# Seams between the stages of a flow-matching backbone, worked token chunk by token chunk

## The diff under test

The three norms at the seams `even_out`/`ffn`, `ffn`/`rg_lru` and `rg_out`/`ffn` become a `Seam`. The last output products of a stage run chunk by chunk; a chunk's squares are summed, inverted and spread between the products of the next chunk, and the first two to four channel tiles of the first chunk are modulated before the stage ends. The squares of the last two channel tiles (the last one in `rg_out`) are no longer added up first but go into the token sums as parts of their own. The next stage's first products run chunk by chunk, both weights of the pair in turn, and the last chunk's sums and spread lie inside them. The spare products at these seams are gone, and the last group of `ffn` 0 no longer uses the joined form of the context products. In `even_in` the last two filter tiles of a pass come one channel tile earlier, ahead of a VectorE row sum, the context butterfly runs before the latent one with a signal of its own, and the two context spectra come before the seven latent ones.

```diff
-def spare_ahead(k, e, ph):
-
-    e.wait_ge(k.acc_free[0], ph.a0 + ph.uses + 1)
-    spare(k, e, SPARE_AHEAD)
...
-    def tensor(self, k, e):
-        if k.sqs:
-            e.wait_ge(k.ss_done, k.sqs)
-        self.stats(k, e)
-        self.spread(k, e)
-        spare(k, e, SPARE_BEHIND)
...
+class Seam:
...
+    def stats(self, k, e, c, parts):
+        c0, m = self.chunks[c]
+        for j in range(m // P):
+            for n, part in enumerate(parts):
+                mm = e.matmul(k.bank[:, 6, c0 // P + j:c0 // P + j + 1], part[:, j * P:(j + 1) * P], k.ones[:, 0:1],
+                              start=(n == 0), stop=(n == len(parts) - 1))
+        mm.then_inc(k.stat_full, 1)
+    def spread(self, k, e, c):
+        c0, m = self.chunks[c]
+        e.wait_ge(k.rstd_ready, self.base + c + 1)
+        if c:
+            e.wait_ge(k.rr_ready, self.spreads + c)
+        for j in range(m // P):
+            mm = e.matmul(k.bank[:, 7, j * P:(j + 1) * P], k.rstd[:, c0 // P + j:c0 // P + j + 1].to_broadcast([P, P]),
+                          k.ident[:, :], start=True, stop=True)
+        mm.then_inc(k.bc_full, 1)
...
+    def scaled(self, k, e, q):
+        c, kk, who, cols, xr = self.where(q)
+        if kk == 0:
+            e.wait_ge(k.rr_ready, self.spreads + c + 1)
+        if q >= 2:
+            e.wait_ge(k.h_ready, self.h_base + q - 1)
+        e.scalar_tensor_tensor(out=xr, in0=k.x[:, kk, cols], scalar=k.coef_a(self.n, who, kk), in1=self.rr[:, cols],
+                               op0=ALU.mult, op1=ALU.mult).then_inc(k.xr_ready, 1)
...
+    def products(self, k, e, pair, use, tokens, parts):
+        rest = len(self.chunks) - 1
+        weights = ((self.first_hi, self.first_lo), (k.w_hi[1], k.w_lo[1]))
+        for c, (c0, m) in enumerate(self.chunks):
+            for s in range(2):
+                if c == 0:
+                    e.wait_ge(k.split_lo[s], pair + 1)
+                    e.wait_ge(k.acc_free[s], use + 1)
+                if c0 + m > tokens[s]:
+                    continue
+                high, low = weights[s]
+                for kk in range(KT):
+                    q = c * KT + kk
+                    if s == 0:
+                        e.wait_ge(k.hi_ready, self.h_base + q + 1)
+                    for n, (w, x) in enumerate(((high, self.hi), (low, self.hi), (high, self.lo))):
+                        if s == 0 and n == 2:
+                            e.wait_ge(k.h_ready, self.h_base + q + 1)
+                        mm = e.matmul(k.acc[s][:, c0:c0 + m], w[:, kk * P:(kk + 1) * P], x[:, kk, self.cols(c)],
+                                      start=(kk == 0 and n == 0), stop=(kk == KT - 1 and n == 2))
+                    if kk == KT - 1 and c0 + m == tokens[s]:
+                        mm.then_inc(k.acc_full[s], 1)
+                    if (c, s, kk) == (0, 0, 0):
+                        self.stats(k, e, rest, parts)
+                    if (c, s, kk) == (0, 0, 5):
+                        self.spread(k, e, rest)
+    def scalar_rest(self, k, e, done):
+        rest = len(self.chunks) - 1
+        for q in range(done, len(self.chunks) * KT):
+            self.high(k, e, q)
+            if q == done:
+                self.root(k, e, rest)
+            if q == 5:
+                self.copy(k, e, rest)
+    def vector_rest(self, k, e, done):
+        rest, count = len(self.chunks) - 1, len(self.chunks) * KT
+        for q in range(done, count):
+            edge = q > done and q % KT == 0
+            if edge:
+                self.low(k, e, q - 1)
+            self.scaled(k, e, q)
+            if q == done:
+                split_lo(k, e, 1, self.pair)
+                self.invert(k, e, rest)
+            elif not edge:
+                self.low(k, e, q - 1)
+        self.low(k, e, count - 1)
...
-        at = [(b, kk) for kk in range(4, KT)] + [(b + 1, kk) for kk in (4, 5)]
+        at = [(b, kk) for kk in range(4, KT)] + [(b + 1, kk) for kk in (3, 4)]
...
-    POS = [("lat", pos, r) for pos, r in enumerate(ORDER_LAT)] + [("ctx", pos, r) for pos, r in enumerate(ORDER_CTX)]
+    POS = [("ctx", pos, r) for pos, r in enumerate(ORDER_CTX)] + [("lat", pos, r) for pos, r in enumerate(ORDER_LAT)]
...
+                e.wait_ge(xh_ready, 2 * p + (1 if part == "ctx" else 2))
...
+                butterfly_ctx(e, steps, hw[:, M_LAT:NT], xh_ctx)
+                steps.settle()
+                e.sem_inc(xh_ready, 1)
                 butterfly_lat(e, steps, hw[:, 0:M_LAT], xh, spec[:, 0:10])
-                butterfly_ctx(e, steps, hw[:, M_LAT:NT], xh_ctx)
                 e.sem_inc(xh_ready, 1)
...
-            with e.Fori(0, ph.pairs) as i:
+            with e.Fori(0, last) as i:
                 for s in range(2):
                     item(k, e, s, i + w0, i + a0, k.rhs_h, T, ready=z_ready, base=0)
-            spare_ahead(k, e, ph)
+            def stats(c):
+                e.wait_ge(k.sq_ready, sq0 + 2 * c + 2)
+                e.wait_ge(k.ss_done, k.summed + KT - 2)
+                seam.stats(k, e, c, sums(c))
+            for c, (c0, m) in enumerate(chunks):
+                for s in range(2):
+                    if c == 0:
+                        e.wait_ge(k.split_lo[s], w0 + last + 1)
+                        e.wait_ge(k.acc_free[s], a0 + last + 1)
+                    for kk in range(KT):
+                        hi, lo = k.rhs_h(kk)
+                        for n, (w, x) in enumerate(((k.w_hi[s], hi), (k.w_hi[s], lo), (k.w_lo[s], hi))):
+                            mm = e.matmul(k.acc[s][:, c0:c0 + m], w[:, kk * P:(kk + 1) * P], x[:, c0:c0 + m],
+                                          start=(kk == 0 and n == 0), stop=(kk == KT - 1 and n == 2))
+                        if kk == KT - 1:
+                            mm.then_inc(k.part_full, 1)
+                        if (c, s, kk) in ((1, 0, 3), (2, 0, 6)):
+                            stats(c - 1)
+                        if (c, s, kk) in ((1, 1, 0), (2, 1, 6)):
+                            seam.spread(k, e, c - 1)
+            e.wait_ge(k.part_full, parts0 + units)
+            for s in range(2):
+                e.sem_inc(k.acc_full[s], 1)
...
+            split_lo(k, e, 1, w0 + last)
+            update(0, 0)
+            update(0, 1)
+            seam.split_first_low(k, e, w0 + ph.pairs)
+            seam.invert(k, e, 0)
+            update(1, 0)
+            e.wait_ge(k.x_new, parts0 + 3)
+            seam.scaled(k, e, 0)
+            seam.scaled(k, e, 1)
+            seam.low(k, e, 0)
+            seam.scaled(k, e, 2)
+            seam.low(k, e, 1)
+            update(1, 1)
+            seam.scaled(k, e, 3)
+            seam.low(k, e, 2)
+            seam.invert(k, e, 1)
+            update(2, 0)
+            seam.low(k, e, 3)
+            update(2, 1)
+            e.wait_ge(k.x_new, parts0 + units)
+            for s in range(2):
+                e.sem_inc(k.acc_free[s], 1)
...
-            norm.tensor(k, e)
...
-                        first_pair(k, e, w0, a0, k.rhs_h, (tokens, tokens), norm.h_base)
+                        norm.products(k, e, w0, a0, (tokens, tokens), norm.sums(len(norm.chunks) - 1))
+                        if both:
+                            e.wait_ge(k.rr_ready, norm.spreads + len(norm.chunks))
+                            spread_c(0)
...
+            def take_last(g, buf, at, ends):
+                e.wait_ge(lo_done, g * HG + (HG + 1))
+                for s in range(2):
+                    e.wait_ge(k.acc_free[s], at[1] + 1)
+                for u, (c, m) in enumerate(units):
+                    c0, width = seam.chunks[c]
+                    slot = m // half
+                    if u in (0, half):
+                        e.wait_ge(k.split_lo[slot], at[0] + 1)
+                    if u >= 6:
+                        e.wait_ge(k.x_new, parts0 + u - 5)
+                    for kk in range(HG):
+                        w1 = m % half * P + kk * half * P
+                        high, low = k.w_hi[slot][:, w1:w1 + P], k.w_lo[slot][:, w1:w1 + P]
+                        hi, lo = hid_hi[buf][:, kk, seam.cols(c)], hid_lo[buf][:, kk, seam.cols(c)]
+                        for n, (w, x) in enumerate(((high, hi), (high, lo), (low, hi))):
+                            mm = e.matmul(out_bank(u)[:, 0:width], w, x, start=(kk == 0 and n == 0),
+                                          stop=(kk == HG - 1 and n == 2))
+                    mm.then_inc(k.part_full, 1)
+                    if (c, m) in ((1, 1), (2, 3)):
+                        e.wait_ge(late_used, used0 + ops)
+                        e.wait_ge(k.sq_ready, sq0 + KT * c)
+                        e.wait_ge(k.ss_done, done0 + (KT - 3) * c)
+                        seam.stats(k, e, c - 1, sums(c - 1))
+                    if (c, m) in ((1, 3), (2, 7)):
+                        seam.spread(k, e, c - 1)
+                e.wait_ge(k.part_full, parts0 + len(units))
+                for s in range(2):
+                    e.sem_inc(k.acc_full[s], KT // 2)
...
```

(162 more changed lines are left out.)

193 lines of the change are left out of this document (137 added, 56 removed).

## What the kernel has to compute

```python
def rmsnorm(x, g):
    y = x * lax.rsqrt(jnp.mean(x * x, axis=-1, keepdims=True) + NORM_EPS)
    return y * g
def modulate(h, shift, scale):
    return h * (1.0 + scale) + shift
for i in range(DEPTH):                       # 0: Hyena convolution + latent attention, 1: RG-LRU recurrence
    h_lat, h_ctx = modulate(rmsnorm(x_lat, ..)), modulate(rmsnorm(x_ctx, ..))
    y_ctx, y_lat = mixer(h_ctx, h_lat)       # input products, mixing, output products
    x_lat = x_lat + m_lat[2] * y_lat         # and x_ctx in layer 0
    x_lat = x_lat + m_lat[5] * swiglu(modulate(rmsnorm(x_lat, norm2_g[i]), m_lat[3], m_lat[4]), ..)
```

## Baseline

| | |
|---|---|
| time, median of three runs | 3385.66 us (3383.9 to 3386.74) |
| the profiled execution's own time | 3384.87 us |
| its span in the profile | 3383.2 us |
| TensorE matmul busy | 3162.0 us, 93% |
| VectorE busy | 1836.0 us, 54% |
| ScalarE busy | 914.9 us, 27% |
| GpSimd busy | 419.3 us, 12% |
| mean granted TensorE clock | 0.963 |

### Its profile

The page is one execution under the profiler, slowest core; times in us unless marked ns, Lnnn a source line. Parts: engine busy times, 40 slices in busy tenths (PEclk is TensorE's granted clock), DMA queues, the critical chain, the costliest instruction groups (busy, mean ns, idle before and its releaser), DMA issues. The chain is left out here.

```text
span 3383.2 us, 38060 instructions
## 1 busy us (share of the span) xinstructions
PE 3162.0 (93%) x14722; PEld 2521.9 (75%) x14722; DVE 1836.0 (54%) x2660; ACT 914.9 (27%) x1049; POOL 419.3 (12%) x391
## 2 busy tenths in 40 slices
PE   7999987999766999999999999899969999999999
PEld 6777854555554888888888888787858888888887
DVE  5666556576687354444554455677773433333333
ACT  4211133444112131111111111477772211111111
POOL 1000000777421200000000011200001000000000
PEclk8999998999888999999999999999989999999999
DMA  5454400003113112222222222211112111111111
GB/s 193 155 176 151 136 2 1 1 1 121 53 49 143 44 41 75 75 74 74 74 74 81 80 85 68 81 37 40 37 69 77 50 50 50 50 43 50 44 55 75
DMA packets 73131, 240.01 MB, mean 71 GB/s; under 512 B 9703, under 2 KB 19303, under 8 KB 71496
## 3 DMA queue, kind: packets, MB, share of 16 engines
q1 hardware_dynamic: 48296, 174.09, 14.8%
q0 software_dynamic: 14240, 50.94, 4.6%
q10 hardware_dynamic: 10496, 13.63, 1.2%
HBM read 212.94 MB, written 25.69 MB: 71 GB/s over the span
## 5 line engine op out<-in xcount | busy, mean ns | idle before, releaser
L254 PE MATMUL bank<-h_pair,w_hi 128*128 128x512 f32 (+1 forms) x2448 | 620.1, 380 | 8.1 <-DVE h_pair L1894 7.2
L254 PEld LDWEIGHTS bank<-h_pair,w_hi 128*128 128x128 f32 x2448 | 442.3, 188 | 97.3 <-issue 8.9
L240 DVE TENSOR_TENSOR w_lo<-w_raw,w_hi 128x1024 fp32r<-128x1024 f32 x194 | 263.9, 1360 | 369.3 <-ACT w_hi L234 366.1
L270 PE MATMUL bank<-h_pair,w_hi 128*128 128x512 f32 x1344 | 366.8, 394 | 0.0
L234 ACT ACTIVATE w_hi<-w_raw 128x1024 fp32r<-128x1024 f32 x194 | 203.9, 1051 | 555.2 <-PE bank L270 218.4
L254 PE MATMUL bank<-h_pair,w_lo 128*128 128x512 f32 (+1 forms) x1224 | 353.4, 379 | 0.0
L1825 DVE SCALAR_TENSOR_TENSOR x<-bank,c_mods,x 128x1024 f32<-128x1024 f32 (+3 forms) x280 | 273.8, 1006 | 144.2 <-PE bank L254 141.1
L270 PEld LDWEIGHTS bank<-h_pair,w_hi 128*128 128x128 f32 x1344 | 228.0, 188 | 43.4
L254 PEld LDWEIGHTS bank<-h_pair,w_lo 128*128 128x128 f32 x1224 | 221.2, 188 | 44.0
L270 PE MATMUL bank<-h_pair,w_lo 128*128 128x512 f32 x672 | 208.3, 391 | 0.0
L270 PE MATMUL bank<-hid_pair,w_hi 128*128 128x512 f32 x704 | 192.9, 395 | 0.0
(11 more groups left out here) (367 smaller groups left out, 5200.2 us busy)
## 6 DMA issues: line engine op xcount, KB each, us to landing
w_raw<-in_weights SPq DMA_DIRECT2D x194, 512.0 KB, 3.2
ada_rows<-in_ada_rows POOLq DMA_DIRECT2D x86, 256.0 KB, 3.7
ada_early<-in_ada_early SPq DMA_DIRECT2D x48, 256.0 KB, 3.0
c_rows<-in_ada_rows POOLq DMA_DIRECT2D x42, 256.0 KB, 3.6
x<-in_x SPq DMA_DIRECT2D x2, 5120.0 KB, 15.3
h_gate<-u_scratch SPq DMA_DIRECT2D x4, 2560.0 KB, 9.9
ada_w<-in_ada_w SPq DMA_DIRECT2D x16, 512.0 KB, 16.9
u_scratch<-uc POOLq DMA_DIRECT2D x12, 640.0 KB, 3.5
```

Of the source, the lines that this page charges most:

```text
L240: e.tensor_tensor(k.w_lo[s][:, :], k.w[s][:, :], k.w_hi[s][:, :].bitcast(F32), ALU.subtract).then_inc(k.split_lo[s], 1)
L254: mm = e.matmul(out[:, c:c + m], w[:, c1:c1 + P], x[:, c:c + m], start=(first and kk == 0 and n == 0), stop=(last and kk == kt - 1 and n = ...
L270: mm = e.matmul(out[:, c:c + m], w, x[:, half, c:c + m], start=(first and n == 0), stop=(last and n == 2))
```

## Measured

Change in run time: -0.44%.

The kernel with the change takes 3368.69 us, median of six runs (3366.78 to 3374.43), against 3385.61 us before: 16.9 us less. The two medians give a ratio of 0.9950; the ratio estimated from all runs is 0.9956, with a 95% interval of 0.9946 to 0.9966. The profiled execution's span is 3365.6 us; before it was 3383.2.

The account below looks back on a forecast made before the run. TensorE was taken to bound the kernel: 3385.7 us, less 14 in the even layer's input products and 7 at the seams, gives about 3364 us, range 3349 to 3378 us.

Parts of the forecast that it names:

- the first term: Even layer's input products: of TensorE's 16.3 us in four waits for the butterflies, 14 us come back.
- the second: Three seams between stages: 42 us come in for 46.8 us without real products; with smoother last products, 7 us saved.
- 46.8 us without real products: Three seams: stretches of 16.8, 15.0 and 15.0 us without real products, expected to go.
- smoother last products: Last products at the seams: counted with the exchange of 46.8 for 42 us into 7 us saved, no own size.
- The token sums: Seams: sums of three parts at two seams and two at the third take 18 us on TensorE.
- The waits at the three stage ends: Stage ends: a barrier after the last update and square stays, about 2 us each, 6 us.
- The growth of the wait for the convolution: Behind the first recurrent products: the 5.0 us wait grows by about 3 us, since its sums finish last.
- The stalls for VectorE's modulated tiles: Next stage's first chunk: VectorE needs 1.5 us a tile against TensorE's 0.7, stalling some 6 us in all.
- The spread: Seams: the spread, 3.8 us or less a seam, stays, about 9 us.
- The strongest case against: VectorE holds first chunks about 20 us, spectra's waits move and save 3: about 3390 us; chance of slower 0.08.

## Afterwards

### Why the total held and both of its terms missed

The forecast was 3364 us, in a range of 3349 to 3378, and the kernel took 3368.7. That total stands on two misses of opposite sign, so its closeness is luck: the first term came out 12 us above its forecast, the second 14 us below.

**The main cause of the gain** is the new order in the even layer's input products. They took 336.1 us before and 309.7 after, with the same products, the same 208 us of VectorE work and no other change in that stretch; put in alone, it gives the same 309.6 us there and takes the whole kernel to 3365.0 us, below the full change's 3368.7.

**The first term was read rightly and sized wrongly.** The forecast counted the four waits of TensorE for the butterflies, 16.3 us, took 14 of them as gain, and stopped there. The gain in the stretch is 26.4 us. The waits went completely, and the other 10.1 us were, nearly all, products at the lower clock: before, each wait of 4.1 us has a stretch of 6.8 us at a granted clock of 0.50 (1.2 of 2.4 GHz) from inside the wait into the products behind it, and after there is none. That it is the clock and not the order was shown with the order of before and spare products in the waits: TensorE stood as long for the butterflies, the granted clock stayed at 1.00, and the stretch fell by 9.5 us, the kernel's median by 7.3. The Trainium skill, in "TensorE: Matmul & The Clock Gate", section "HAM oscillation — how this bites in real kernels", describes a loop in which each wait, there for a DMA, puts the array back to half rate, so that the price is paid every time round; the trace agrees, four waits and four stretches of 6.8 us. The granted clock from 100 to 500 us, 0.96, could be read in the trace before, and the forecast did not use it.

**The term that failed is the seams.** Forecast was a gain of 7 us: 46.8 us without real products go, 42 us come in, and 2 us more were credited to smoother last products, for which no row was given. Measured is a loss of 6.7 us in the three stretches, 224.6 to 231.3. The costs that were named come to 39 us, no more than forecast; what failed are costs put at nothing, the clock on the products first. Point by point:

- The token sums were forecast at 18 us on TensorE and take 18.2. They count: with the extra parts left out of the sums, 11.6 us of them, the kernel took 3357.6 us, 11.1 less, and the seams gained 5.2 us against the kernel before. Less of the products lay in half clock in that kernel too (13.6 us against 27.4), so what the parts cost is in part the clock.
- The waits at the three stage ends were forecast at 6 us and are 1.4, 1.1 and 3.5. The growth of the wait for the convolution was forecast at 3 us and is 2.8. The stalls for VectorE's modulated tiles were forecast at 6 us; TensorE's waits for them (their high and low halves) add up to about 5. The spread takes 6.9 us where 9 were counted. Of the 46.8 us, the 1.7 us of the conditioning vector's spread did not go; they moved behind the stretch.
- Left out: the products themselves became 12.1 us slower. Before, the half clock of the seams lay mostly on spare products, sums and waits, and on 8.6 us of products; without the spares it lies on 27.4 us of products, which at half rate is about 9 of the 12.1 us (an estimate). The longest stretch, 10.2 us, is at the start of the last feed-forward block. Filling the stage ends with spares took away the half clock behind the second and third of them, yet the seams shrank by only 1.8 us: at the third, VectorE then held TensorE at about 1.45 us a channel tile. So the clock is one of two limits there that lie close together, and removing it alone buys little. The kernel's time did not move (3369.7 against 3368.7 us), since the untouched attention and convolution took 3.7 us more in that trace.
- Left out too: two new waits of 2.2 and 2.7 us. Before, the second half of the last weight pair was split behind 13.6 us of the first half's products at the first seam; chunk by chunk there are only 5.4 us (6.8 and 3.4 at the third seam). At the first seam the split took 3.2 us instead of 1.2 while GpSimd was adding squares. It took as long before (3.20 us), hidden behind the longer piece:

```profile
1153.51 2.93 POOL L1972 TENSOR_TENSOR ss<-ss,sq_ev 128x1280 f32<-128x1280 f32 x1 [11.13 <-ACT sq_ev L1963]
```

```profile
1154.34 3.17 DVE L241 TENSOR_TENSOR w_lo<-w_raw,w_hi 128x1024 fp32r<-128x1024 f32 x1 [2.46 <-ACT w_hi L235]
```

The Trainium skill, in "SBUF — State Buffer", section "Who interferes with whom", says that a VectorE operation with two inputs in SBUF contends with a GpSimd operation that reads SBUF, that the ports they share are an exclusive lock, and that the order of issue decides which of the two blocks. The trace agrees: GpSimd's addition starts first and ends at 1156.44, and the split ends at 1157.51, about its own length later.

**Not foreseen:** the attention and the convolution, untouched by the change, take 2.7 us more (659.3 against 656.6), and 6.3 to 6.4 us more in the traces of the three other kernels with the new order of the input products; with the old order and filled waits it is 656.6. In the three, half clock holds 14 us longer in this stage (138.6 us against 124.7 before); in the full change's trace it does not (124.9 us). Why it differs is open. There is one trace of each kernel, and executions of one kernel differ by as much (3366.8 to 3374.4 us for the full change), so it is not shown that the new order causes the loss. It was also not tried which part of the new order suffices. The trace argues for the context spectra first: the butterflies' end moves only from 144.1 to 143.0 us, but the first latent spectrum is now issued at 146.6, where before TensorE asked for it at 140.2.

The strongest case against, 3390 us, had VectorE hold the first chunks by 20 us and the spectra's waits move instead of go. VectorE does hold TensorE at the third seam, but by a few us, and the spectra's waits went without a successor.

### What to carry to other kernels

Price a wait of the engine that bounds the kernel with the clock behind it: here 4.1 us of waiting cost 6.5. Where spare work goes from a seam, look at what the clock will lie on next, and count small matrix products (sums against one column) at their own duration, since they take TensorE's time like any other once the wait that hid them is gone. When a stage is cut into chunks, check every operation that was hidden behind the long piece, and whether the engine that feeds the next stage keeps up with the shorter one.

### What the runs showed of the hardware

A product of one column in float32 counts as two records and 0.24 us (2.36 us for ten), about as much as a full spread of 128 columns (1.05 us for four). Behind such products the clock also fell without a wait. At the first seam after, TensorE ran products, then 24 records of sums from 1180.2 to 1183.0 us, then products again with no gap between; the granted clock was 0.50 from 1183.9 to 1187.3, and TensorE was busy through all of it:

```profile
1183.90:1187.30 3.40, 3.40 (x19) 3.40 (x18) 0.76 (x2) 0.00 (x0) 0.00 (x0) 0.50 0.00 0
```

It does not follow every time: behind the same sums at 1165.9 to 1168.6 us the clock stayed at 1.00. In the kernel that sums one part, with 8 records in place of 24, no fall begins behind a chunk's sums inside the last output products of either of the first two seams.
